# Projection, norms and first feed-forward tiles in two column halves, and three gate tiles first in the merge

## The chip, the cores and the metric

One core of a Trainium2 chip runs the whole program. The metric is the device time of one execution in microseconds (us); the median of three runs is taken. The engines are named as in the profile: PE (TensorE, matrix products; PEld its weight loads), DVE (VectorE), ACT (ScalarE), POOL (GpSimd) and SP (SyncE, which only starts transfers here). Each runs its own list of instructions in order, and they wait for each other by semaphores.

## The reference

One layer of a streaming encoder for 512 prompt positions and 32 sample positions, width 1024. The part that matters begins after the state-space scan (output `y`, 2048 wide) and the windowed attention (output `att`, 1024 wide):

```
g_ssm, g_att = split(sigmoid(gates))                # gates: columns of h @ w_in
merged = g_ssm * (y_ssm @ w_ssm_out) + g_att * (y_att @ w_att_out)
x  = x + g1 * rmsnorm(merged @ w_out, norm_mix_post)
hn = rmsnorm(x, norm_ffn_pre) * (1 + sc2) + sh2     # sc2, sh2, g2: silu(c) @ w_ada + b_ada
gate, up = split(hn @ w_ffn_in)                     # 2 x 2816 columns
gate = causal_dwconv(gate)                          # width 3
x  = x + g2 * rmsnorm((silu(gate) * up) @ w_ffn_out, norm_ffn_post)
```

`y_ssm` itself is a product with `silu(z)` followed by an RMS norm over each of 8 groups of 256 channels.

## The kernel before

Everything is held transposed: 128 channels on the partitions, and 548 columns (512 prompt positions, a gap of 4, 32 sample positions). A matrix product is built of tiles of 128 output channels. To keep fp32 accuracy, weights and activations are split into a high part (rounded) and a low part (the rest), and each product of a 128x128 block is three matmuls: high by high, high weight by low activation, low weight by high activation. Each is done for two halves of 274 columns, so a tile over 1024 input channels takes 8 x 2 x 3 = 48 matmuls. The helper `multiply` does that (L183), one block of 8 steps of input per weight tile.

Weights come as a stream of 512 KB tiles (class `Stream`): SP loads tile n into one of three raw slots (L139) once the tile three before it is split; ACT rounds it to `w_hi` (L155), POOL subtracts to get `w_lo` (L161). There are two slots for split tiles, so ACT can round tile n only when PE has done tile n-2, and POOL can subtract only after that. `w.used` counts the weight tiles that PE has done.

The stages, each closed by a barrier of all engines:

- **Merge** (L1426 to L1641). PE does the last attention gate tile G1 (of `hp`, the normalised input), then eight attention output tiles ("att tiles", of `hq`), then for each of the 8 output tiles one gate tile (of `hp`) and one state-space tile of two weight tiles (of `y`), then projection tile 0, whose steps wait for `mlo_s`. Beside the att tiles the groups of `y` are normalised. For a group g: SP loads it (`load_y`, L1448) into one of four buffers; ACT squares it (`square`, L1495); DVE adds its two halves (`add_squares`, L1548); PE sums over partitions with a product with ones (`sum_squares`, L1610); ACT takes the root (`y_root`, L1501); DVE inverts it (L1569) and scales both halves (L1573); ACT rounds them (`y_hi`, L1507); POOL subtracts (`y_lo`, L1477). Only after `y_lo(g)` may group g+4 be loaded into that buffer. DVE's `gated(m)` (L1555) takes att tile m out of PSUM; att tile m+2 waits for it by `m_s`. ACT's loop over m does the square and root of group m+1, then `y_hi(m-1)`, then rounds the weights of att tile m+2, which waits for att tile m. POOL's loop over m does `w_lo` of att tile m+2, then `y_lo(m-1)`. The sum of group m+1 stands in att tile m.
- **Projection and norms** (L1644 to L1808). Seven more projection tiles; ACT takes each out and squares it, DVE sums the squares (L1727). Then PE is given little: a norm (root, L1731), the residual (L1734, L1737), squares of the new x and their sum (L1765), the second norm (L1742), the modulated activation (L1751, L1753), its high part on ACT (L1717), its low part on POOL (L1677), and the first feed-forward tile step by step as the low parts come. The modulation rows (`w_ada`, L203) and their turning into columns (L210) stand between.
- **Feed-forward in** (L1814 to L1919). 44 tiles, gate and up in turn; ACT takes a gate tile out (L1866), DVE does the convolution and products (L1891 to L1906), which free the up tile's PSUM slot.
- **Feed-forward out** (L1929 on). 8 tiles of 22 steps, the last in two column parts, and the final norm.

Of the kernel before, what the change touches and what calls it, by code (L numbers as in the profile page):

```python
# [34 lines left out]
P = 128  # L35
# [43 lines left out]
def build_layer(nc, i, o, scratch):  # L79
# [9 lines left out]
    with top:  # L89
# [21 lines left out]
        class Stream:  # L111
# [4 lines left out]
            def __init__(self, stack, tag, sources, base, ready, following):  # L116
# [5 lines left out]
                self.block = 0  # L122

# [3 lines left out]
            def hl_slot(self, n):  # L127
                return (self.base + n) % HL_SLOTS
# [19 lines left out]
            def split_hi(self, act, n):  # L148
# [4 lines left out]
                if n >= HL_SLOTS:  # L153
                    act.wait_ge(self.used, n - HL_SLOTS + 1)  # L154
# [17 lines left out]
            def multiply(self, pe, out, hi, lo, first, last, done=None):  # L172
# [11 lines left out]
                if k == KB - 1:  # L184
                    mm.then_inc(self.used, 1)
                elif done is not None:
                    mm.then_inc(done, 1)
# [1217 lines left out]
        with ExitStack() as st:  # L1405

            G1, A0 = 0, 1
            N1 = A0 + KB
            src = [i["w_gate"][8 + KB - 1]] + [i["w_att"][m] for m in range(KB)]
            for m in range(KB):  # L1410
                src += [i["w_gate"][m], i["w_ssm"][2 * m], i["w_ssm"][2 * m + 1]]
# [5 lines left out]
            w = Stream(st, "m", src, NCH + GROUPS * GT + 1, True, [])  # L1417
            tmp = [sb(st, f"tmp{n}", [P, TW]) for n in range(3)]
# [7 lines left out]
            with ExitStack() as ms:  # L1426
# [6 lines left out]
                al = [th[:], tmp[2][:], yl[Y_SLOTS - 1][:, 0, :], yl[Y_SLOTS - 1][:, 1, :]]  # L1433
                snorm = sb(ms, "snorm", [P, 16])
                (in_c, yn_s, yhi_s, ylo_s, th_s, m_s, dve_s, ahi_s, alo_s, ev_s, sq_s, add_s, ss_s, root_s, rec_s,
                 mhi_s, mlo_s) = sems(
                    ms, "m_c m_yn m_yhi m_ylo m_th m_m m_dve m_ahi m_alo m_ev m_sq m_add m_ss m_root m_rec m_mhi m_mlo")
# [3 lines left out]
                def sum_slot(g):  # L1441
                    return slot(3 - g % 2)

                with nc.Block(no_gpsimd_drain=True) as block:
                    @block.sync
                    def _(sp):
                        def load_y(g):
                            sp.dma_start(flat(yl[g % Y_SLOTS]), scratch["y"][g * P:(g + 1) * P, :]).then_inc(in_y[g % Y_SLOTS], 16)  # L1448

                        load_y(0)  # L1450
                        for t in range(KB):
                            if t >= 4:
                                sp.wait_ge(alo_s, t - 3)
                            sp.dma_start(al[t % 4], scratch["att"][:, t, :]).then_inc(in_att[t % 4], 16)
                            if t == 3:
                                load_y(1)
                                sp.dma_start(snorm[:], i["ssm_norm"]).then_inc(in_c, 16)
                                w.load(sp, RAW_SLOTS)
                                load_y(2)
                        w.load(sp, RAW_SLOTS + 1)  # L1460
                        sp.wait_ge(alo_s, KB)
                        load_y(3)
                        w.load(sp, RAW_SLOTS + 2)
# [9 lines left out]
                    def _(pool):  # L1473
# [6 lines left out]
                        for n in range(A0 + 2):  # L1480
# [709 lines left out]
```

## Time and profile before

| | us |
|---|---|
| median of three runs (1433.67 to 1438.44) | 1434.98 |
| the profiled execution | 1436.78 |
| its span, first to last instruction | 1435.0 |
| PE busy in the span | 1339.5 |
| DVE, POOL, ACT busy | 809.9, 530.9, 508.1 |
| mean granted TensorE clock | 0.959 of full speed |

In the profile a row of the timeline gives its start, its duration, the engine (SPq is SP's queue), line, operation, output and input, and in brackets how long the engine had been idle before it and who ended that. A row of a table of stretches gives the stretch, its length, the busy time of each engine with its count of instructions, the granted clock (1.00 is full speed), and the share of the transfer engines and the GB/s. Matmul records overlap, so spacing and not duration tells the pace.

### The profile page before, as it was taken

How to read it: one execution, taken by the hardware profiler on the slowest of the kernel's cores; microseconds unless marked ns; L12 is line 12 of the kernel's file. 1: busy time of each engine (PE TensorE's matmuls, PEld its weight loads, DVE VectorE, ACT ScalarE, POOL GpSimd, SP SyncE). 2: the span in 40 equal slices, each digit the busy share in tenths (PEclk: the TensorE clock that was granted, in tenths of full speed). 3: DMA queues.
4: the chain of work that ended last, by engine and by line, in shares of the span. 5: the costliest groups of instructions: out<-in, count | busy, mean ns of one | idle time of the engine just before them, and what ended most of it. 6: DMA issues, size and time to landing. Idle time of an engine off the chain costs nothing. (4 is left out here: it accounts for less than half of the span.)

```text
span 1435.0 us, 24802 instructions
## 1 busy us (share of the span) xinstructions
PE 1339.5 (93%) x10265; PEld 1255.5 (87%) x10265; DVE 809.9 (56%) x1288; ACT 508.1 (35%) x879; POOL 530.9 (37%) x315
## 2 busy tenths in 40 slices
PE   4699998999999999998798999988999999999996
PEld 1489988899899999998788999974899999999996
DVE  1745316898898898894780000337466666660105
ACT  2212425455455455453441222332332233332221
POOL 0533322332332333332464443332344444443443
PEclk8699989999999999999899999998799999999998
DMA  8275414433433433334331222541222222222221
GB/s 364 99 265 134 122 53 140 126 95 117 138 102 117 129 112 116 117 100 170 101 106 59 88 89 89 205 187 40 75 89 89 88 84 83 87 90 88 82 81 63
DMA packets 74015, 164.31 MB, mean 115 GB/s; under 512 B 28240, under 2 KB 42352, under 8 KB 70432
## 3 DMA queue, kind: packets, MB, share of 16 engines
q1 hardware_dynamic: 73904, 162.74, 35.2%
q8 instruction: 81, 1.33, 0.4%
q14 instruction: 30, 0.25, 0.1%
HBM read 147.10 MB, written 16.07 MB: 114 GB/s over the span
## 5 line engine op out<-in xcount | busy, mean ns | idle before, releaser
L161 POOL TENSOR_TENSOR w_lo<-raw_w,w_hi 128x1024 fp32r<-128x1024 f32 x174 | 429.0, 2466 | 730.3 <-ACT w_hi L155 730.3
L183 PE MATMUL psum<-hp_hi,w_hi 128*128 128x274 f32 x1472 | 449.8, 306 | 22.4 <-POOL hp_lo L284 13.4
L183 PE MATMUL psum<-hp_lo,w_hi 128*128 128x274 f32 x1472 | 430.9, 293 | 0.0
L183 PE MATMUL psum<-hp_hi,w_lo 128*128 128x274 f32 x1472 | 430.2, 292 | 0.0
L155 ACT ACTIVATE w_hi<-raw_w 128x1024 fp32r<-128x1024 f32 x174 | 184.1, 1058 | 547.0 <-PE psum L183 502.1
L183 PEld LDWEIGHTS psum<-hp_hi,w_hi 128*128 128x128 f32 x1472 | 281.7, 191 | 36.5 <-POOL hp_lo L284 16.1
L183 PEld LDWEIGHTS psum<-hp_lo,w_hi 128*128 128x128 f32 x1472 | 284.5, 193 | 1.3
L183 PEld LDWEIGHTS psum<-hp_hi,w_lo 128*128 128x128 f32 x1472 | 282.7, 192 | 0.0
L183 PE MATMUL psum<-hq_hi,w_hi 128*128 128x274 f32 x832 | 248.7, 299 | 12.5 <-POOL hq_lo L1677 8.5
L183 PE MATMUL psum<-hq_hi,w_lo 128*128 128x274 f32 x832 | 245.5, 295 | 0.0
L183 PE MATMUL psum<-hq_lo,w_hi 128*128 128x274 f32 x832 | 244.2, 294 | 0.0
L183 PEld LDWEIGHTS psum<-hq_hi,w_hi 128*128 128x128 f32 x832 | 161.3, 194 | 16.3 <-POOL hq_lo L1677 11.6
L183 PEld LDWEIGHTS psum<-hq_lo,w_hi 128*128 128x128 f32 x832 | 162.4, 195 | 0.4
L183 PEld LDWEIGHTS psum<-hq_hi,w_lo 128*128 128x128 f32 x832 | 160.8, 193 | 0.0
L1096 DVE SCALAR_TENSOR_TENSOR cv<-raw,gp_all,cv 128x548 f32<-128x548 f32 x96 | 93.1, 976 | 14.2 <-ACT cv L978 12.2
L183 PE MATMUL psum<-y_hi,w_hi 128*128 128x274 f32 x256 | 75.4, 295 | 6.2 <-POOL y_lo L1477 6.2
L1588 DVE SCALAR_TENSOR_TENSOR tmp<-th,psum 128x548 f32<-128x548 f32 x8 | 5.8, 723 | 126.2 <-PE psum L183 126.2
L183 PE MATMUL psum<-y_lo,w_hi 128*128 128x274 f32 x256 | 75.1, 293 | 0.0
L183 PE MATMUL psum<-y_hi,w_lo 128*128 128x274 f32 x256 | 75.0, 293 | 0.0
L1891 DVE COPY fr<-fpar 128x2 f32<-128x2 f32 x22 | 41.2, 1874 | 58.9 <-ACT fr L1866 58.9
L1902 DVE SCALAR_TENSOR_TENSOR fs<-th,tmp 128x548 f32<-128x548 f32 x22 | 53.0, 2408 | 32.1 <-ACT th L1873 32.1
L1123 DVE TENSOR_SCALAR dec<-acs_b,tok_all 128x128 f32<-128x128 f32 (+1 forms) x160 | 66.1, 473 | 8.4 <-PE psum L1272 8.4
(263 smaller groups left out, 2033.0 us busy)
## 6 DMA issues: line engine op xcount, KB each, us to landing
raw_w<-in_w_grp SPq DMA_DIRECT2D x58, 512.0 KB, 3.8
raw_w<-in_w_ffn_in SPq DMA_DIRECT2D x44, 512.0 KB, 3.6
ada<-in_w_ada SPq DMA_DIRECT2D x12, 1024.0 KB, 20.6
raw_w<-in_w_ffn_out SPq DMA_DIRECT2D x22, 512.0 KB, 3.5
acs_b<-mem_acs SPq DMA_DIRECT2D x8, 1096.0 KB, 5.6
raw_w<-in_w_ssm SPq DMA_DIRECT2D x16, 512.0 KB, 3.5
ada_o<-in_w_ada SPq DMA_DIRECT2D x4, 2048.0 KB, 11.3
raw_w<-in_w_qkv SPq DMA_DIRECT2D x13, 512.0 KB, 4.9
```

The costliest lines, as they stand in the source:

```text
L155: act.activation(flat(w_hi[self.hl_slot(n)]), raw_w[self.raw_slot(n)][:], ACT.Copy).then_inc(self.hi_done, 1)
L161: eng.tensor_tensor(flat(w_lo[self.hl_slot(n)]), raw_w[self.raw_slot(n)][:], flat(w_hi[self.hl_slot(n)]).bitcast(F32), ALU.subtract).then_ ...
L183: mm = pe.matmul(out[:, h, :], w, x[:, cols], start=first and j == 0, stop=last and j == 2)
L1096: ins = dve.scalar_tensor_tensor(out=cv[:, t, :], in0=raw[:, t, 1 + k:1 + k + TW], scalar=par(g, GP_W + 4 * t + k, GP_W + 4 * t + k + 1), ...
L1123: ins = dve.tensor_scalar(dec[u % 2][0:L, r, 0:L], acs_b[0:L, r, c0:c0 + L], tok_all[0:L, g, c, 2, r:r + 1], 0.0, ALU.add, ALU.min)
L1588: link(dve, dve.scalar_tensor_tensor(out=halves(tmp[0][:]), in0=halves(th[:]), scalar=1.0, in1=slot(m % 2), op0=ALU.add, op1=ALU.mult))
L1891: link(dve, dve.tensor_copy(r[:, LEAD + S0 - 2:LEAD + S0], fpar[:, f, 4:6]))
L1902: dve.scalar_tensor_tensor(out=sl[f % 2][:], in0=th[:], scalar=1.0, in1=c[:], op0=ALU.add, op1=ALU.mult).then_inc(fsl_s, 1)
```

## The change

**Merge.** The gate tiles 0 and 1 are done right after G1, ahead of the att tiles, so that three gate tiles stand first; gate tile m+2 comes behind state-space tile m. The sum of group m+2 stands in att tile m (group 0's in gate tile 0, group 1's in gate tile 1). The steps of state-space tile 0 wait one by one for `ylo_s`. The orders of ACT and DVE are rewritten; POOL's loop over m and SP's loads of groups 4 to 7 stay as they were. Four att low parts wait for other buffers.

```
 # ACT
+w.split_hi(act, A0 + 1); gate_tanh(1, 2, slot(0)); att_hi(6); att_hi(7); y_root(1); square(2)
 for m in range(GROUPS + 1):
-    if m + 1 < GROUPS:
-        square(m + 1)
-        y_root(m + 1)
     if m >= 1:
         y_hi(m - 1)
     if m < GROUPS:
         w.split_hi(act, A0 + m + 2)
+    if m + 2 < GROUPS:
+        y_root(m + 2)
+    if m + 3 < GROUPS:
+        square(m + 3)
 # DVE (before: gated(m-1), add_squares(m+1), reciprocal(m), scaling(m))
+y_norm(0); att_lo(6); att_lo(7); y_reciprocal(1); y_norm(1); add_squares(2); add_squares(3)
+for g in range(2, GROUPS):
+    y_reciprocal(g)
+    if g + 2 < GROUPS:
+        add_squares(g + 2)
+    gated(g - 2)
+    y_norm(g)
 # PE
+tile(0, hp_hi, hp_lo)
+tile(1, hp_hi, hp_lo, 0, 2)
+pe.wait_ge(ev_s, 1)
+tile(0, hp_hi, hp_lo, 1, 4)
 for m in range(KB):
-    if m >= 2:
+    if m < 2:
+        pe.wait_ge(th_s, m + 1)
+    else:
         pe.wait_ge(m_s, m - 1)
     for k in range(KB):
         ...
-        if k == 4 and m + 1 < GROUPS:
-            sum_squares(m + 1)
+        if k == 3 and m + 2 < GROUPS:
+            sum_squares(m + 2)
```

**Projection and norms.** A helper `half` does the 24 matmuls of one tile for one column half. All eight projection tiles are done for the first half (tiles 0 and 1 at the end of the merge), then for the second in the order 2, 3, 4, 5, 0, 1, 6, 7, from weights that stay split in four extra slots (`wt`) and the two of `wx`, now allocated earlier. The norms, the residual and the modulated activation are done in half tiles, those of the first half beside the second pass of PE. Four feed-forward tiles (F0 to F0+3, before one) are done in this stage: first halves tile by tile, then the second halves of three of them interleaved step by step, then that of the fourth. The low part of the activation is on DVE (before POOL):

```
+def h_lo(c):
+    h, t = divmod(c, KB)
+    dve.wait_ge(hhi_s, c + 1)
+    dve.tensor_tensor(half_of(hq_lo[:, t, :], h), tmp[c % 3][:, 0:HW], half_of(hq_hi[:, t, :], h).bitcast(F32),
+                      ALU.subtract).then_inc(hlo_s, 1)
 ...
-pool.tensor_tensor(hq_lo[:, t, :], tmp[t % 3][:], hq_hi[:, t, :].bitcast(F32), ALU.subtract).then_inc(hlo_s, 1)
+for n in range(4):                       # PE, first halves
+    for k in range(KB):
+        if n == 0:
+            pe.wait_ge(hlo_s, k + 1)
+        w.half(pe, psum[:, ffn_bank(n), 0:HW], F0 + n, k, hq_hi, hq_lo, 0)
+        if n == 0 and k == 4:
+            out_squares(1)
 ...
+for k in range(KB):                      # PE, second halves
+    pe.wait_ge(hlo_s, KB + k + 1)
+    for n in range(3):
+        w.half(pe, psum[:, ffn_bank(n) + 1, 0:HW], F0 + n, k, hq_hi, hq_lo, 1, w.used)
```

The root's inverse and the turned columns are kept in PSUM; the transfers of x and `w_ada` are in halves.

**Feed-forward.** The stage begins with tile F0+4. From there four slots for split tiles are used in turn instead of two, so a weight tile is split three tiles ahead. The turning of the last modulation rows (gate2) moves into feed-forward out, behind its tile 1. The extra slot for the last weight tile goes.

## Rows read from the trace of the kernel before

**Rows 1.** The page: busy time by engine, and the clock in 40 slices.

```profile
PE 1339.5 (93%) x10265; PEld 1255.5 (87%) x10265; DVE 809.9 (56%) x1288; ACT 508.1 (35%) x879; POOL 530.9 (37%) x315
...
PEclk8699989999999999999899999998799999999998
```

**Rows 2.** Busy time by stretch: merge in two parts, norms, feed-forward in.

```profile
667.96:778.40 110.44, 89.76 (x610) 85.87 (x611) 63.12 (x48) 44.52 (x56) 53.30 (x28) 0.91 0.37 122
778.40:906.40 128.00, 128.00 (x1008) 128.00 (x1008) 14.29 (x18) 29.74 (x35) 52.08 (x21) 1.00 0.27 84
...
957.40:1017.80 60.40, 45.36 (x180) 26.29 (x181) 39.68 (x55) 17.57 (x26) 14.93 (x10) 0.75 0.09 24
...
1017.80:1260.00 242.20, 242.17 (x1897) 242.20 (x1898) 154.80 (x139) 75.60 (x100) 109.54 (x80) 0.99 0.29 90
```

**Rows 3.** Waits of PE, 660 to 785 us: total, times, longest.

```profile
PE psum L1610 <- DVE tmp L1548: 11.4, 7, 5.4
PE psum L183 <- POOL y_lo L1477: 6.2, 1, 6.2
```

**Rows 4.** Timeline of ACT, POOL, SP and DVE around att tile 2.

```profile
701.92 1.06 ACT L155 ACTIVATE w_hi<-raw_w 128x1024 fp32r<-128x1024 f32 x1 [0.52 <-PE psum L183]
...
712.41 1.12 ACT L1495 ACTIVATE ysq<-yl 128x1096 f32<-128x1096 f32 x1 [1.56 <-DMA yl<-mem_y]
...
703.06 2.52 POOL L161 TENSOR_TENSOR w_lo<-raw_w,w_hi 128x1024 fp32r<-128x1024 f32 x1 [5.35 <-ACT w_hi L155]
705.53 3.20 POOL L1477 TENSOR_TENSOR y_lo<-yl,y_hi 128x548 fp32r<-128x548 f32 x2
...
761.06 2.63 POOL L1477 TENSOR_TENSOR y_lo<-yl,y_hi 128x548 fp32r<-128x548 f32 x2
...
708.75 0.33 SPq L1448 DMA_DIRECT2D yl<-mem_y  x1
...
709.69 1.49 DVE L1573 SCALAR_TENSOR_TENSOR yl<-yl,snorm,y_rstd 128x548 f32<-128x548 f32 x2
711.10 0.72 DVE L1555 SCALAR_TENSOR_TENSOR mrg<-mrg,psum 128x548 f32<-128x548 f32 x1
713.57 1.78 DVE L1548 TENSOR_TENSOR tmp<-ysq 128x548 f32<-128x548 f32 x1 [1.75 <-ACT ysq L1495]
```

**Rows 5.** Groups by line, 660 to 770 us: table load and inverse.

```profile
L1501 ACT ACT_TABLE_LOAD x1 | 1.3, 1283 | 0.0
...
L1569 DVE RECIPROCAL y_rstd<-y_rstd 128x548 f32<-128x548 f32 x8 | 28.5, 3567 | 0.0
```

**Rows 6.** Stretches right after two idle times of PE (5.4 and 6.2 us).

```profile
688.00:693.20 5.20, 5.17 (x18) 4.69 (x19) 4.95 (x3) 0.72 (x1) 0.00 (x0) 0.50 0.23 88
...
763.70:769.40 5.70, 5.65 (x27) 5.65 (x28) 0.00 (x0) 0.00 (x0) 0.00 (x0) 0.56 0.03 12
```

**Rows 7.** Waits of PE, 905 to 1020 us.

```profile
PE psum L183 <- POOL hq_lo L1677: 8.5, 8, 3.2
```

**Rows 8.** Timeline of PE and DVE, end of merge to feed-forward.

```profile
912.98 0.39 PE L183 MATMUL psum<-hp_hi,w_hi 128*128 128x274 f32 x1 [1.05 <-DVE hp_lo L1579]
...
909.21 2.18 DVE L1590 TENSOR_TENSOR mrg<-mrg,tmp 128x548 f32<-128x548 f32 x1
...
991.59 0.76 DVE L1753 TENSOR_SCALAR tmp<-tmp,gain,mod 128x512 f32<-128x512 f32 x2
...
993.02 1.93 DVE L1753 TENSOR_SCALAR tmp<-tmp,gain,mod 128x512 f32<-128x512 f32 x2
...
1019.62 1.91 DVE L1882 TENSOR_SCALAR fpar<-fpar 128x88 f32<-128x88 f32 x1 [2.38 <-DMA fpar<-in_fpar]
```

**Rows 9.** A stretch of the projection with its transfer rate.

```profile
920.00:928.00 8.00, 8.00 (x66) 8.00 (x65) 1.82 (x1) 3.25 (x5) 2.40 (x1) 1.00 1.02 399
```

**Rows 10.** Groups by line and shape, 1380 to 1435 us: narrower DVE operations.

```profile
L2024 DVE TENSOR_TENSOR fo<-fo,psum 128x384 f32<-128x384 f32 x4 | 2.2, 542 | 0.0
...
L2024 DVE TENSOR_TENSOR fo<-fo,psum 128x164 f32<-128x164 f32 x4 | 1.2, 312 | 0.0
```

More of the change, by code:

```diff
@@ L186, in multiply, with half @@
                 elif done is not None:
+                    mm.then_inc(done, 1)
+            def half(self, pe, out, n, k, hi, lo, h, done=None):
+                if k == 0:
+                    self.wait_split(pe, n)
+                wh, wl = w_hi[self.hl_slot(n)][:, k, :], w_lo[self.hl_slot(n)][:, k, :]
+                for j, (w, x) in enumerate(((wh, hi), (wh, lo), (wl, hi))):
+                    mm = pe.matmul(out, w, x[:, k, h * HW:(h + 1) * HW], start=k == 0 and j == 0, stop=k == KB - 1 and j == 2)
+                if k == KB - 1 and done is not None:
                     mm.then_inc(done, 1)
@@ new lines, in _ @@
+                        w.split_hi(act, 1)
+                        square(0)
+                        att_hi(0)
+                        act.wait_ge(w.used, G1 + 1)
+                        act.activation(halves(mrg[:, KB - 1, :]), slot(0), ACT.Tanh, scale=0.5).then_inc(ev_s, 1)
+                        w.split_hi(act, 2)
+                        y_root(0)
+                        square(1)
+                        for t in range(1, 4):
+                            att_hi(t)
+                        w.split_hi(act, A0)
@@ new lines, in _ @@
+                        for m in range(KB):
+                            if m + 2 < KB:
+                                w.split_hi(act, O0 + m + 2)
+                            out_tile(m)
+                        row(0)
+                        out_root(0)
+                        w.split_hi(act, F0)
+                        out_tile(8)
+                        square(0)
+                        square(1)
+                        w.split_hi(act, F0 + 1)
+                        out_tile(9)
+                        square(2)
@@ L1761, in _ @@
+                        h_lo(15)
                     @block.tensor
                     def _(pe):
[L1763 to L1773 removed]
@@ L1792, in _, with sums @@
[L1792 to L1803 removed]
+                        def sums(bank, src, first, last):
+                            return pe.matmul(psum[:, bank, 0:HW], ones[:], src, start=first, stop=last)
@@ L1808, in _ @@
-                        turn(1, 7)
+                            w.half(pe, psum[:, ffn_bank(3) + 1, 0:HW], F0 + 3, k, hq_hi, hq_lo, 1, w.used)
+                        w.block = (F0 + 4) * KB
             tile_s, = sems(st, "z_tile")
```

619 lines of the change are left out of this document (408 added, 211 removed).

## The prediction, made before the changed kernel ran

> **What bounds the kernel now.** I read the page's first two parts first. PE is busy 1339.5 of 1435.0 us, so the time is PE's own work plus its idle and half-clock stretches, and the clock line dips in few slices [rows 1]. The table of stretches then says which stages hold them. In the second part of the merge and in feed-forward in PE is busy without a break at full clock: 128.0 us for 21 weight tiles, 6.1 us a tile of 48 matmuls, so 0.127 us a matmul [rows 2]. Nothing can be won there. The first part of the merge takes 110.4 us for 12 weight tiles (73.2 us) and 8 sums (0.83 us each, 6.6 us): 30.6 us are lost. In the norms stretch (60.4 us, clock 0.75, DVE busy 39.7) PE has one feed-forward tile, the modulation rows and the small sums, some 23 us: about 37 us are lost [rows 2]. The waits of PE name the owners: DVE's sums of squares and POOL's `y_lo` in the merge [rows 3], POOL's `hq_lo` behind the norms [rows 7]. The change addresses both places. The amount of matmul work stays (halves are the same 274-column matmuls, in another order), so everything hangs on the waits.
>
> **Merge, start.** Times are on the clock of this trace. G1 ends at 667.96 + 6.1 = 674.1. Gate tiles 0 and 1 with a sum each (6.9 us) end at 681.0 and 687.9; their waits are met (G1's tanh is now taken at 674.1). Att tile 0 runs its first four steps (3.05) to 691.0 and then meets the sum of group 2. That waits for `add_squares(2)`, which on DVE is behind the inverse and scaling of group 1; that is behind `y_root(1)`, and that on ACT behind the rounding for att tile 1, which waits for gate tile 1. From 687.9: rounding 1.06, tanh 0.63, two roundings of att 1.3, the change of the activation table 1.28 [rows 5], root 0.72, inverse 3.57 [rows 5], scaling 1.49 [rows 4], add 0.73, and small steps: 698.9. So PE is idle 7.9 us. After idle times of 5.4 and 6.2 us the trace shows PE at about half clock for 5.2 and 5.6 us [rows 6], a loss of some 2.7 us; I take 2.4 to 2.7 here. Att tile 0 ends at 705.3, att tile 1 (with 1.1 us wait for its sum) at 713.4.
>
> **Merge, att tiles 2 to 5: the step that decides.** Att tile 2 waits for `gated(0)`. DVE now has `add_squares(4)` ahead of `gated(0)`. The squares of group 4 need its load; the load needs `y_lo(0)`; POOL does that behind `w_lo` of att tile 3, whose rounding on ACT waits for att tile 1 to end. In the trace before this chain is there in full: PE ends att tile 1 at 701.8, ACT rounds at 701.92, POOL subtracts at 703.06, `y_lo(0)` at 705.53 for 3.20, SP issues the load at 708.75, ACT squares at 712.41 [rows 4]. Its cost was small since the square of group 4 was asked for one tile later and nothing else stood behind it: ACT waited 1.56. Now ACT asks for it right behind the rounding, and PE waits for the end of the chain. From the end of att tile 1: 6.95 to the issue (0.5 less, since with an idle DVE the pair takes 2.63 [rows 4]: 6.4), 3.66 for the load, 1.16 for the square, 0.73 for the add (1.78 only while POOL works beside it), 0.72 for `gated`, 0.2 for the hops: 12.9 us. The same holds for att tiles 3, 4 and 5 with groups 5, 6 and 7: `y_lo(m-1)` always stands behind `w_lo` of att tile m+2. Four stalls of 12.9 are 51.6. Each is longer than those behind which the clock fell, so each tile starts at half clock: 6.1 + 0.83 + 2.7 = 9.6 us, 38.5 for four. Att tile 5 ends at 713.4 + 51.6 + 38.5 = 803.5. Bounds for a stall: 4.5 if the load were there in time (rounding, root, square, add, `gated` remain in a row), 14.4 with the full 3.20 and the contended add; for the clock, 0 and 3.2 a tile.
>
> **Merge, end.** Att tile 6 needs no square (6.1). Att tile 7 waits 0.9 for DVE's inverse of group 7. They end at 816.6. State-space tile 0 starts 0.9 later behind `gated(7)`; its steps wait one by one, and only the last two are late (`y_lo(7)` is behind a `w_lo` that waits for its first half): 12.2 + 1.0, end 830.7. Before, the wait for `y_lo` was 6.2 [rows 3] and a slow restart followed. Then 20 weight tiles without a stall, 122.0 as in [rows 2]: 952.7. Before, the same work ended at 906.4. The merge costs **46.3 us more**.
>
> **Projection tile 0 and 1.** Step 7 of tile 0 waits for the last merged tile: in the trace until 912.98, with a wait of 1.05, since 42 matmuls stood ahead of it; the last add took 2.18 beside POOL [rows 8]. Now 21 matmuls stand ahead (2.7 us), so PE waits 3.9. With the second tile's half it ends at 916.4 (old clock), 2.4 later for the same work. The block change costs 0.4. Tile 2 is first rounded (1.06) and subtracted (2.4) there, and before that was hidden under tile 1: PE starts at 920.4, idle 3.6 to 4.0. Then six halves of 3.05 and two pieces of the rows (0.9 each), paced by POOL's 2.4 and by the transfers: weights 0.5 MB and 1 MB of `w_ada` a tile, at the 399 GB/s of [rows 9] 3.8 us for the first two, less later. With or without a slow restart (5.5 us for the first half) the first pass ends near 943.
>
> **Second pass and norms.** DVE's cost of a half tile, interpolated between 0.54 for 384 and 0.31 for 164 columns [rows 10]: 0.43. PE's second pass needs 8 x 3.05 = 24.4, rows 1.8, turning 1.8, nine sums of 0.41: 31.8 from 943, with stalls of 0.8 and 1.1 where ACT takes a tile out only behind the roundings, so 977. ACT and DVE finish the first half of the activation meanwhile: residual from 947 (1.0 a half tile), second inverse at 966.5, modulated tiles at 1.27 each with the low part on DVE, last at 977.5. First halves of four feed-forward tiles: 12.2, rows 3.7, eight sums 3.3, a stall of 1.1 at the sum of out squares and of 0.9 at the last squares of x, 998.5. DVE meanwhile does inverse 1.9, eight residuals of 1.25 and inverse 1.9 for the second half, to 996. Then eight modulated tiles of 1.5 (product 0.43, scaling of two parts 0.47, low part 0.43, hops 0.17), low parts from 998.5 to 1009, with PE (nine matmuls, 1.14) in step; the fourth tile's half is 3.05: 1013.2. What speaks for the low part on DVE: beside POOL's subtraction the pair of scalings took 1.93, alone 0.76 [rows 8]; if the 1.2 us were its own cost, the 16 half tiles would cost 16 x 0.5 = 8 us more, the upper bound. The lower bound is that PE is never late in the second pass, -2.
>
> **Feed-forward.** Before, this stage began at 1017.8 with one tile done; now at 1014.2 with four done. Its first tile waits for ACT's rounding and the first evacuation (1.8), to 1016.0, its second (1022.1) for DVE's first chain. That starts with the transfer of `fpar`, the scaling (1.91 beside POOL [rows 8]), convolution 2.3, tanh 0.7, two products 1.8, and POOL has two `w_lo` in a row beside it: 1025.3, a stall of 3.2. By then F0 to F0+4 are done; before, that point was 1017.8 + 4 x 6.1 = 1042.2. Gain 16.9. Off go 0.8 for the slow restart and 1.5 for the turning moved to the last stage, where PE is the bound: **14.6 us gained**. Bounds: 22 and 5. The scaling row also bears on a rule: an operation on 88 columns took 1.91 us and ended 0.05 after POOL's [rows 8].
>
> The Trainium skill (SBUF — State Buffer, Who interferes with whom) says that VectorE in a two-port mode or with two SBUF inputs and a GpSimd operation take a shared pair in turn, the second waiting for the whole of the first. By that rule the two `w_lo` side by side hold DVE's small copy up as I reckoned; without it the stall would be near 0.6 and the gain 17. The same rule speaks against the low part on VectorE only where POOL splits a weight tile, twice in this stage.
>
> **Sum.** 46.3 - 14.6 = +31.7 on the profiled 1436.8 (span 1435.0 and 1.8 around it): 1468.5. The median of the runs was 1.8 below that execution: **1467 us**.
>
> **Rivals.**
> - *The load is in time.* If group 4's load did not end the wait (some order of POOL that I read wrongly), a stall is 4.5: att tile 5 ends at 713.4 + 4 x (4.5 + 6.9) = 759, the rest of the merge follows at 908, +2, and the whole is 1422. It decides from a stall below 9 us on. For it: in the trace ACT's wait for the load was only 1.56 [rows 4]. Against it: the order of POOL and the slots are unchanged, and the sum is asked for a tile earlier. 5%.
> - *PE runs through.* All sums come in time, att tiles take 6.9: merge -17, norms -14.6, 1403. It needs DVE to do `gated(0)` ahead of the squares, against its order. 3%.
> - *The halves bring nothing.* DVE's small operations cost more than interpolated and ACT's order stops PE in the second pass, so that the norms gain 0 to 5: 1477 to 1484. For it: about 90 half operations on DVE with a fixed part of 0.14 each [rows 10]. 12%.
> - *The clock stays.* If a tile after a stall kept full speed, 1467 - 11 = 1456; if it stayed low for the whole tile, +10. Against the first: rows 6. 10%, inside the range.
>
> **Chances.** The chain of stalls holds in some form: 92%, of which the forecast with its own spread 70%. The range 1449 to 1483 takes the bounds of the stalls (-4 to +6 over four), the clock (-11 to +5) and the norms (-7 to +10), not added up. No change from this kernel's runs can be told below 0.3%, 4.3 us. Slower 0.91, the same 0.01, faster 0.08.
>
> **What would show it.** Right: four idle times of PE of 12 to 14 us, one before each of att tiles 2 to 5, ended by DVE's `gated`, with ACT waiting for a load of `y` before each, and the clock at half behind them; one of 8 us inside att tile 0 before a sum; then feed-forward in beginning some 43 us later than before, but with four tiles done. Wrong: the wait inside the att tiles under 9 us, or the norms stretch longer than before with PE idle over 15 us.

## The result, and the profile after

The changed kernel takes 1476.05 us (median of 4 runs, 1471.01 to 1477.20) against 1436.45 us for the kernel before (4 runs): the ratio is 1.027, 95% interval 1.0239 to 1.0302. It is slower, 9 us above the forecast and inside the range. The profiled execution has a span of 1475.4 us and took 1477.20.

The page, to be held against [rows 1]: busy time by engine, and TensorE's clock in 40 slices.

```profile
PE 1338.1 (91%) x10265; PEld 1261.2 (85%) x10265; DVE 799.2 (54%) x1343; ACT 514.7 (35%) x915; POOL 528.5 (36%) x309
...
PEclk7599989999999999999777999999999999999998
```

PE does the same work, with the same number of matmuls. The clock line has a new dip of three slices, some 110 us, in the first part of the merge. The stretches of the changed kernel, cut at the first matmul of the merge, of state-space tile 0, of the projection, and of the sixth feed-forward tile:

```profile
673.16:819.74 146.58, 85.35 (x560) 82.02 (x560) 60.61 (x46) 43.83 (x56) 45.82 (x25) 0.79 0.27 89
819.74:955.35 135.61, 134.91 (x1057) 134.48 (x1057) 14.32 (x18) 32.01 (x38) 59.69 (x26) 1.00 0.27 82
955.35:1080.36 125.01, 106.56 (x742) 94.77 (x741) 80.75 (x131) 47.35 (x94) 37.01 (x21) 0.96 0.42 154
1080.36:1475.40 395.04, 380.32 (x2952) 378.96 (x2952) 169.64 (x196) 110.04 (x143) 171.36 (x106) 0.98 0.25 80
```

The merge takes 282.2 us. In the trace of before it ran from 667.96 to 906.43, 238.5 us [rows 2]: 43.7 more. For the stretch from its end to the sixth feed-forward tile, whose first matmul is at 1043.83 there, and for the rest, the same view of before has these two rows:

```profile
906.43:1043.83 137.40, 120.83 (x758) 101.14 (x757) 69.87 (x82) 43.27 (x59) 45.92 (x27) 0.88 0.36 131
1043.83:1435.00 391.17, 376.44 (x2938) 375.08 (x2936) 186.89 (x187) 109.05 (x143) 165.23 (x108) 0.99 0.27 84
```

So that stretch is 12.4 us shorter, and what follows is 3.9 longer: the gate's modulation rows are turned there now, and the sixth tile itself takes 7.73 us in place of 6.09, at a granted clock of 0.78 behind PE's wait of 2.43. The merge began at 673.16 and not 667.96: 5.2 us in stages that the change doesn't touch. 5.2 + 43.7 - 12.4 + 3.9 = 40.4, the difference of the spans. The 5.2 are not counted as the change's: over the eleven experiments below, none of which edits the stages ahead of the merge, the merge began anywhere between 663.2 and 672.2. What decides it is open.

PE's waits from 670 to 960 us, against [rows 3]:

```profile
PE psum L188 <- DVE mrg L1642: 50.8, 5, 12.6
PE psum L1714 <- DVE tmp L1635: 10.5, 2, 9.3
...
PE psum L188 <- POOL y_lo L1535: 0.7, 2, 0.4
```

The first row is `gated`: four waits of 12.39 to 12.58 before att tiles 2 to 5, and one of 0.89 before state-space tile 0. The second is the sum of group 2 in att tile 0 (9.25) and that of group 3 (1.23). The wait for `y_lo`, 6.2 in [rows 3], is nearly gone. Timeline of the chain behind the end of att tile 1 (PE's last matmul ended at 720.17), which answers to [rows 4]:

```profile
720.27 1.06 ACT L160 ACTIVATE w_hi<-raw_w 128x1024 fp32r<-128x1024 f32 x1 [4.75 <-PE psum L188]
...
721.40 2.34 POOL L166 TENSOR_TENSOR w_lo<-raw_w,w_hi 128x1024 fp32r<-128x1024 f32 x1 [6.12 <-ACT w_hi L160]
723.70 2.63 POOL L1535 TENSOR_TENSOR y_lo<-yl,y_hi 128x548 fp32r<-128x548 f32 x2
...
726.36 0.33 SPq L1497 DMA_DIRECT2D yl<-mem_y  x1
...
730.00 1.12 ACT L1560 ACTIVATE ysq<-yl 128x1096 f32<-128x1096 f32 x1 [8.07 <-DMA yl<-mem_y]
...
731.15 0.73 DVE L1635 TENSOR_TENSOR tmp<-ysq 128x548 f32<-128x548 f32 x1 [11.80 <-ACT ysq L1560]
731.79 0.72 DVE L1642 SCALAR_TENSOR_TENSOR mrg<-mrg,psum 128x548 f32<-128x548 f32 x1
...
732.57 0.60 PE L188 MATMUL psum<-hq_hi,w_hi 128*128 128x274 f32 x1 [12.39 <-DVE mrg L1642]
```

Read it from the end: PE is released by `gated`, but `gated` was held by the add ahead of it in DVE's queue, the add by the square, the square by a load (8.07 of idle ACT, where before it was 1.56), and the load was issued 0.03 after `y_lo` let go of the buffer. A wait that names DVE is here a wait for a buffer that POOL holds. Right behind the first of these stalls, as in [rows 6], the granted clock of the stretch is 0.62, between its two levels of 1.2 and 2.4 GHz (behind the other three it is 0.71, 0.50 and 0.62):

```profile
732.57:737.70 5.13, 5.13 (x26) 5.09 (x27) 4.83 (x3) 0.00 (x0) 0.00 (x0) 0.62 0.00 0
```

PE's waits from 955 to 1095 us, against [rows 7]:

```profile
PE psum L200 <- POOL wt_lo L166: 5.0, 2, 4.0
PE psum L200 <- DVE hp_lo L1685: 3.7, 1, 3.7
PE psum L188 <- DVE fs L2199: 2.4, 1, 2.4
PE psum L2014 <- DVE osum L1937: 2.3, 1, 2.3
PE psum L188 <- ACT fr L2160: 2.2, 1, 2.2
```

The eight waits for `hq_lo` are gone. The 1.05 for the last merged tile [rows 8] is now 3.67, since half as many matmuls stand ahead of it.

### The profile page after: what moved, and what is told of

Read it like the earlier page. It is cut to its first block and busy times, and to the rows that moved or that the text cites. A ratio compares the mean times of both kernels' runs of the same rounds, so it can differ in the third digit from the quotient of the medians.

```text
span 1475.4 us, 24926 instructions
## 1 busy us (share of the span) xinstructions
PE 1338.1 (91%) x10265; PEld 1261.2 (85%) x10265; DVE 799.2 (54%) x1343; ACT 514.7 (35%) x915; POOL 528.5 (36%) x309
## 5 line engine op out<-in xcount | busy, mean ns | idle before, releaser
L166 POOL TENSOR_TENSOR w_lo<-raw_w,w_hi 128x1024 fp32r<-128x1024 f32 x135 | 336.6, 2495 | 630.8 <-ACT w_hi L160 630.8
L188 PE MATMUL psum<-hq_hi,w_hi 128*128 128x274 f32 x448 | 136.7, 305 | 54.5 <-DVE mrg L1642 49.9
L188 PEld LDWEIGHTS psum<-hq_hi,w_hi 128*128 128x128 f32 x448 | 89.0, 199 | 56.3 <-DVE mrg L1642 50.7
L188 PE MATMUL psum<-hq_hi,w_lo 128*128 128x274 f32 x448 | 133.8, 299 | 0.0
L188 PE MATMUL psum<-hq_lo,w_hi 128*128 128x274 f32 x448 | 133.4, 298 | 0.0
L166 POOL TENSOR_TENSOR wx_lo<-raw_w,wx_hi 128x1024 fp32r<-128x1024 f32 x32 | 76.9, 2405 | 108.1 <-ACT wx_hi L160 108.1
L188 PE MATMUL psum<-hq_hi,wx_lo 128*128 128x274 f32 x320 | 92.8, 290 | 0.0
L188 PE MATMUL psum<-hq_hi,wx_hi 128*128 128x274 f32 x320 | 92.7, 290 | 0.0
L188 PE MATMUL psum<-hq_lo,wx_hi 128*128 128x274 f32 x320 | 92.6, 289 | 0.0
L188 PEld LDWEIGHTS psum<-hq_lo,w_hi 128*128 128x128 f32 x448 | 89.4, 200 | 0.3
```

The source lines that it names most:

```text
L166: eng.tensor_tensor(flat(w_lo[self.hl_slot(n)]), raw_w[self.raw_slot(n)][:], flat(w_hi[self.hl_slot(n)]).bitcast(F32), ALU.subtract).then_ ...
L188: mm = pe.matmul(out[:, h, :], w, x[:, cols], start=first and j == 0, stop=last and j == 2)
```

## The experiments

All are changes to the changed kernel unless it is said otherwise. The place at which the merge starts moves by up to 10 us from one profiled execution to another, so each is read by stage too. This table is worked out from the first matmul of each stretch in every profiled execution; the last column is the median of all runs, 4 to 12 a kernel (us). The kernel before, run again beside each group of experiments, had medians of 1435.22 (e1 to e4), 1435.74 (e5 to e8) and 1435.57 (e9 to e11), and the ratios below are to those.

```
                                   merge starts   merge   to 6th FFN tile   rest    median
before                                 667.96     238.5       137.4         391.2   1436.45
changed                                673.16     282.2       125.0         395.1   1476.05
e1 gated first                         668.59     269.8       127.4         395.0   1459.89
e2 y_lo early                          667.81     250.4       127.0         395.1   1440.79
e3 merge reordered                     668.26     222.0       127.3         395.1   1413.40
e4 filler                              663.70     279.1       124.9         395.1   1464.65
e5 old merge                           664.43     236.0       127.2         395.1   1427.82
e6 low parts on POOL                   666.44     284.9       125.4         395.1   1471.32
e7 = e3 + low parts on POOL            665.30     222.0       128.7         393.6   1411.48
e8 = e3 + inverse in PSUM              663.17     212.6       127.0         395.1   1402.35
e9 sums in PSUM                        667.32     282.9       121.7         395.1   1469.61
e10 = e8 + sums in PSUM                672.18     213.1       124.5         393.6   1400.57
e11 = e10 + low parts on POOL          666.63     213.4       123.3         395.0   1400.12
```

**e1: `gated` ahead of the squares.** It takes the queueing away and leaves the late load.

```diff
                         for g in range(2, GROUPS):
                             y_reciprocal(g)
+                            gated(g - 2)
                             if g + 2 < GROUPS:
                                 add_squares(g + 2)
-                            gated(g - 2)
                             y_norm(g)
```

> The changed kernel with one pair swapped on DVE: gated(g-2) stands ahead of add_squares(g+2), so att tiles 2 to 5 no longer wait for the squares before they start. Theory A (the load of y groups 4 to 7, behind y_lo and w_lo, ends the stall): the idle time moves to the sum inside each of these tiles, behind its fourth step, and shrinks only by the 3.05 us of four steps and the 0.8 of gated: from 12.4 to about 8.6 us, four times 3.9 less, 1476 - 15 = 1460 us. Theory B (it is the order of gated and squares alone that costs): idle times of about 1 us are left, 1430 us or less.

Measured: 1459.89 us, ratio to before 1.0161 (1.0125 to 1.0196), where theory A had 1460. Part of that closeness is luck: the merge is 12.4 us shorter than in the changed kernel, not 15, and it began 4.6 us earlier in the profiled execution. PE's waits, 665 to 850 us:

```profile
PE psum L1714 <- DVE tmp L1635: 46.8, 6, 9.5
```

The stalls have moved from before the tiles to the sums inside them (8.71 to 9.52) and are about as long as before less the four steps and the `gated` that now run during them. Had DVE's order alone been the cause, they would have been about 1 us (theory B). The order decides where the wait is felt and what PE can do ahead of it; that the wait is for the load is what e2 tests.

**e2: `y_lo` early.** It leaves DVE's order and makes the load early: the rounding and the low part of group m are done one att tile sooner, ahead of the `w_lo` that waits for a weight slot.

```diff
-                            if m >= 1:
-                                y_lo(m - 1)
...
+                            if m < GROUPS:
+                                y_lo(m)
```

(and `y_hi(m)` for `y_hi(m - 1)` on ScalarE.)

> The changed kernel with y_hi and y_lo of each group one iteration earlier on ACT and POOL (y_lo(m) ahead of w_lo of att tile m+2), DVE's order as in the change. Theory A: the loads of groups 4 to 7 land before ACT asks for them; what is left before att tiles 2 to 5 is rounding, root, square, add and gated in a row, 4.4 us instead of 12.4; 32 us less, and up to 8 us more from the clock: 1436 to 1444 us. Theory B: the idle times stay at 12 us, 1476 us.

Measured: 1440.79 us, ratio 1.0043 (1.0026 to 1.006), merge 31.8 us shorter. PE's waits, 665 to 850 us:

```profile
PE psum L188 <- DVE mrg L1642: 20.3, 5, 4.9
PE psum L1714 <- DVE tmp L1635: 11.1, 2, 9.9
```

Four waits of 4.85 to 4.86 remain, where the prediction's rival "the load is in time" had reckoned 4.5: root, square, add and `gated` in a row behind the att tile. So the load was 7.6 of each 12.5 us; the rest is DVE's order, with the square ahead of `gated`. The shorter stalls did not bring the clock back: the four tiles behind them take 8.8 to 9.2 us, only 0.6 less in all than in the changed kernel, so of the "up to 8 us more from the clock" next to nothing came. The 9.9 in att tile 0 is untouched, as it must be: no load is late there.

**e3: the merge reordered.** Both edits, and DVE's order turned so that what PE waits for comes first: `gated(m-1)`, the squares of m+2, then inverse and scaling of m+1; the sum is asked for two steps later (k == 5); at the start the square of group 2 goes ahead of the root of group 1, and one load of a weight is issued sooner.

```diff
-                        for g in range(2, GROUPS):
-                            y_reciprocal(g)
-                            if g + 2 < GROUPS:
-                                add_squares(g + 2)
-                            gated(g - 2)
-                            y_norm(g)
-                        gated(KB - 2)
-                        gated(KB - 1)
+                        for m in range(1, KB + 1):
+                            gated(m - 1)
+                            if m + 2 < GROUPS:
+                                add_squares(m + 2)
+                            if m + 1 < GROUPS:
+                                y_reciprocal(m + 1)
+                                y_norm(m + 1)
...
-                                if k == 3 and m + 2 < GROUPS:
+                                if k == 5 and m + 2 < GROUPS:
```

> The changed kernel with its three gate tiles first, but y_hi and y_lo one iteration earlier, DVE in the order gated(m-1), squares(m+2), inverse and scaling (m+1), the square of group 2 ahead of the root of group 1, the sum in the att tiles behind step 6 instead of 4, and one att weight load ahead of two att loads. Theory A: no idle time over 1.5 us is left in att tiles 1 to 7, an att tile takes 7 us, and the stage from the start of G1 to the end of state-space tile 0 falls from 160 to about 92 us: 1476 - 65 = 1411 us, range 1402 to 1422, faster than the kernel before. Rival C (DVE itself is the bound of the att tiles, since its add takes 1.8 us beside POOL): 8.5 us a tile, 1424 us.

Measured: 1413.40 us (1412.19 to 1415.97), ratio 0.9844 (0.9814 to 0.9874): 1.6% faster than before. The merge takes 222.0 us, 60.2 less than in the changed kernel and 16.5 less than before; another 6.2 us by the traces lie behind it and are the halves'. The new tile order is thus compatible with a fast merge, once the other queues are turned with it. What it is worth by itself is not shown: no run has the old tile order with the low parts early and DVE's queue turned, and the five edits of e3 were not taken apart beyond e1 and e2. What is left is in DVE's timeline, beside POOL's:

```profile
713.04 3.56 DVE L1651 RECIPROCAL y_rstd<-y_rstd 128x548 f32<-128x548 f32 x1
716.64 3.64 DVE L1657 SCALAR_TENSOR_TENSOR yl<-yl,snorm,y_rstd 128x548 f32<-128x548 f32 x2
720.21 0.71 DVE L1642 SCALAR_TENSOR_TENSOR mrg<-mrg,psum 128x548 f32<-128x548 f32 x1
720.84 1.25 DVE L1635 TENSOR_TENSOR tmp<-ysq 128x548 f32<-128x548 f32 x1
...
717.14 2.55 POOL L166 TENSOR_TENSOR w_lo<-raw_w,w_hi 128x1024 fp32r<-128x1024 f32 x1 [1.45 <-ACT w_hi L160]
```

DVE is busy for 26.89 of the 26.99 us from 715.79 on: it has become the bound, 8.95 us an att tile (rival C had 8.5), and PE waits 1.55 to 2.62 at each of five sums. The two scalings take 3.64 where they took 1.49 in [rows 4].

**e4: filler.** 80 small matmuls of no use in each of the four stalls, to keep PE at work. The wait for `root_s` guards the bank that the filler overwrites.

```diff
+                                if m + 2 < GROUPS:
+                                    pe.wait_ge(root_s, m + 1)
+                                    for q in range(FILL):
+                                        pe.matmul(sum_slot(m + 2)[:, 0, :], hp_hi[:, 0, 0:P], hq_hi[:, 0, 0:HW], start=True, stop=True)
```

> The changed kernel with 80 filler matmuls (their result is overwritten by the next sum and goes nowhere) in each of the four idle times before att tiles 2 to 5; no wait is changed. They take 10 us and fit in 12.4. The clock theory: each att tile after a stall now runs at full clock, 6.9 instead of 9.1 us: 4 x 2.2 = 9 us less, 1467 us. Rival: the clock was not what made those tiles long, or the fillers hold others up: 1476 us or more.

Measured: 1464.65 us, ratio 1.0208 (1.017 to 1.0246). The number meets the expectation (1467), but in good part by luck: the profiled execution began its merge 9.5 us earlier than the changed kernel's, and the merge itself is only 3.1 us shorter. The four tiles took 4.5 us less together, and the stalls 1.3 more. The first two of the four starts behind the stalls (each with 2.5 to 2.7 us of idle PE left between filler and tile; the third, from 765.33, took 4.87 at a clock of 0.71, and the fourth, from 786.62, took 3.58 at 1.00):

```profile
723.56:728.70 5.14, 5.14 (x27) 5.06 (x27) 4.83 (x3) 0.00 (x0) 0.00 (x0) 0.67 0.01 3
745.31:748.90 3.59, 3.59 (x26) 3.53 (x27) 3.59 (x3) 0.00 (x0) 0.00 (x0) 1.00 0.02 5
```

Two of four ran at full clock, the others didn't. The same 26 or 27 matmuls take 3.6 us at full clock and 4.9 to 5.1 in the others: what the clock costs a tile is 1.3 to 1.6 us in its first half, and 2.2 on the mean of the changed kernel's four tiles (36.5 us against four of 6.1 for a tile and 0.83 for its sum). The whole tiles of e4 took 8.8, 7.3, 8.5 and 7.3 us. Why every second one fell back is open.

**e5: the old merge.** The projection and norms of the change behind the merge of before, which measures the second half of the change alone. (The diff to the kernel before is the change without its merge: tile order, DVE's and PE's loops of the merge stay as they were.)

```diff
-                            w.multiply(pe, slot(0), hp_hi[:, k, :], hp_lo[:, k, :], k == 0, k == KB - 1)
+                            w.half(pe, psum[:, 0, 0:HW], O0, k, hp_hi, hp_lo, 0, w.used)
+                        for k in range(KB):
+                            w.half(pe, psum[:, 2, 0:HW], O0 + 1, k, hp_hi, hp_lo, 0, w.used)
```

> The merge as before (its order of source tiles, eight full gate and feature tiles in the old sequence, the old places of the low parts on GpSimd), with the projection, the norms and the first feed-forward tiles in two halves as in the changed kernel. It measures the second half of the change by itself. Theory A (the trace after, where the stretch from the end of the merge to the fifth feed-forward tile is 10.8 us shorter than before and the turning of gate tile 2 costs 2.2 back): 1435.2 - 8.6, about 1427, range 1423 to 1430, and the difference of the changed kernel to it, about 49 less 5 of the start stage that moves from run to run, is the price of the new merge. By the prediction's own sum (14.6 gained) it would be 1421. Rival B (the halves bring nothing where the merge ends at the old place, since what they gain is then lost to waits for weights): 1433 to 1437.

Measured: 1427.82 us, ratio 0.9953 (0.9931 to 0.9974), 7.9 us below before's median of 1435.74 in the same group of runs, 6.8 by the ratio. The halves do gain, 6.8 to 7.9 us here (6.3 behind the merge by the traces, 8.5 in the changed kernel), and not 14.6, and the changed kernel's merge costs 46.2 over this one's by the traces (282.2 - 236.0). The rival "the halves bring nothing" falls.

**e6 and e7: low parts on POOL.** The 16 half-tile subtractions go back to GpSimd, in the changed kernel and in e3.

```diff
                         for n in range(2, KB + 4):
                             w.split_lo(pool, O0 + n)
+                        for c in range(KB):
+                            h_lo(c)
                         w.split_lo(pool, F0 + 4)
                         w.split_lo(pool, F0 + 5)
+                        for c in range(KB, 2 * KB):
+                            h_lo(c)
```

> The changed kernel with one edit undone: the low parts of the normalised activations (16 half tiles) are made by GpSimd again, eight ahead of its weight halves of the second pass and eight behind, in place of VectorE. Theory A: VectorE's low part of a half tile took 0.44 us and the chain in which they stand was paced by 1.35 us per half tile; with 16 of them gone from VectorE and GpSimd's needing about 1.5 to 1.6 us each at half the width of the old 3.2 us ones, the pace of the second half goes to about 1.6, so 8 x 0.25 = 2 us slower, 1 to 4 over the changed kernel, 1477 to 1480. Rival B: GpSimd has room and VectorE is the engine that paces the chain (it also holds the wait for the shared port), so the time falls by 1 to 3 us, 1473 to 1475.

> The version with the reordered merge (1413.4 us) with the same edit, the low parts of the normalised activations on GpSimd. The stretch behind the merge is the same as in the changed kernel, so both theories expect of it what they expect of the changed kernel: A 1414 to 1417, B 1410 to 1412. A different sign here than there would say that the place of the merge's end against the weight loads decides, not the engine.

Measured: 1471.32 (ratio 1.0249, 1.0227 to 1.0271) and 1411.48 (0.9831, 0.9812 to 0.985): the intervals overlap those of their partners, and by stage the sum of the two columns behind the merge is 0.4 us more and 0.1 us less. Theory A (slower) falls in both. The medians lie 4.7 and 1.9 us below their partners', on rival B's side, and e7's is inside its 1410 to 1412; but the profiled executions began their merge 6.7 and 3.0 us earlier than their partners and gained next to nothing behind it, so that agreement is luck. No difference that can be told is left. Rows show why. The pace of the second half is 1.35 us a half tile in either. With the low part on DVE (changed kernel):

```profile
1054.17 0.43 DVE L1965 TENSOR_TENSOR tmp<-mrg,psum 128x274 f32<-128x274 f32 x1
1054.64 0.61 DVE L1968 TENSOR_SCALAR tmp<-tmp,gain,mod 128x238 f32<-128x238 f32 x2
1055.17 0.43 DVE L1957 TENSOR_TENSOR hq_lo<-tmp,hq_hi 128x274 fp32r<-128x274 f32 x1
1055.53 0.43 DVE L1965 TENSOR_TENSOR tmp<-mrg,psum 128x274 f32<-128x274 f32 x1
```

and with it on POOL (e6):

```profile
1053.14 0.43 DVE L1972 TENSOR_TENSOR tmp<-mrg,psum 128x274 f32<-128x274 f32 x1
1053.60 0.97 DVE L1975 TENSOR_SCALAR tmp<-tmp,gain,mod 128x238 f32<-128x238 f32 x2
1054.49 0.42 DVE L1972 TENSOR_TENSOR tmp<-mrg,psum 128x274 f32<-128x274 f32 x1
...
1053.77 0.77 POOL L1830 TENSOR_TENSOR hq_lo<-tmp,hq_hi 128x274 fp32r<-128x274 f32 x1 [0.58 <-ACT hq_hi L1885]
```

DVE is busy end to end in both. The subtraction of 0.43 that left it came back as 0.36 more in the pair of scalings: the first piece starts 0.17 ahead of POOL's operation and keeps its 0.41, and the second, of 32 columns, takes 0.65 in place of 0.30 and ends at 1054.57, 0.04 behind POOL's.

**e8: the inverse in PSUM.** e3 with DVE's inverse written to the bank of the group's sum, so that the scaling has one operand in SBUF and not two.

```diff
-                            dve.reciprocal(rs[:, g % 2, :], rs[:, g % 2, :]).then_inc(rec_s, 1)
+                            dve.reciprocal(sum_slot(g), halves(rs[:, g % 2, :])).then_inc(rec_s, 1)
...
-                                dve.scalar_tensor_tensor(out=y, in0=y, scalar=snorm[:, 2 * g + t:2 * g + t + 1], in1=rs[:, g % 2, :],
+                                dve.scalar_tensor_tensor(out=halves(y), in0=halves(y), scalar=snorm[:, 2 * g + t:2 * g + t + 1], in1=sum_slot(g),
```

(PE's next sum into that bank waits for the scaling in place of the root.)

> The version with the reordered merge (1413.4 us), with the inverse root of a group written to the bank of its sum instead of to SBUF, and read from there by the two scalings of the group, which so have one operand in SBUF and one in PSUM. In that version the scaling took 3.64 us and each sum waited 1.55 to 2.62 us behind VectorE, 9.2 us in five waits. Theory C (VectorE is the bound of that merge, and its long scalings are long because GpSimd works beside them on the same access to SBUF): the scaling falls to 1.5 to 1.9 us, the five waits go, the attention tiles fall from 8.95 to 7.5 to 8.5 us, 1400 to 1410, about 1405. Rival D (the length of the scaling is its own, two inputs of 544 columns in whatever memory): 3.6 us still, 1413 within 2.

Measured: 1402.35 us (1399.61 to 1405.23), ratio 0.9775 (0.9756 to 0.9795), merge 9.4 us shorter than in e3. Timeline of DVE and POOL at a like place:

```profile
722.02 1.48 DVE L1657 SCALAR_TENSOR_TENSOR yl<-yl,snorm,psum 128x548 f32<-128x548 f32 x2
...
724.08 1.44 DVE L1635 TENSOR_TENSOR tmp<-ysq 128x548 f32<-128x548 f32 x1
...
722.51 2.42 POOL L166 TENSOR_TENSOR w_lo<-raw_w,w_hi 128x1024 fp32r<-128x1024 f32 x1 [1.48 <-ACT w_hi L160]
```

POOL's subtraction runs across the scalings again, and they take 1.48. So the 3.64 was not their own length, and rival D falls. The waits at the sums fall from 9.2 in five to 2.1 in two, an att tile takes 7.02, and the clock of this stretch is 1.00.

**e9 to e11: the sums of squares in PSUM.** In the projection, twelve of the fourteen additions of a square get their running sum in the bank that later takes the sum over partitions.

```diff
-                            total = half_of(out_sum, h)
-                            dve.tensor_tensor(total, sqo[(c - 1) % 2] if j == 1 else total, sqo[c % 2], ALU.add).then_inc(add_s, 1)
+                            part = psum[:, O_BANK[h], 0:HW]
+                            total = half_of(out_sum, h) if j == KB - 1 else part
+                            dve.tensor_tensor(total, sqo[(c - 1) % 2] if j == 1 else part, sqo[c % 2], ALU.add).then_inc(add_s, 1)
```

> The changed kernel with one edit in the projection: the running sum of the squared output tiles of a column half (VectorE, 14 additions) is kept in the PSUM bank that later takes the sum over partitions, and only the last addition of a half writes to SBUF. So 12 of the 14 additions have at most one operand or result more in SBUF than the new square. Theory A (additions between two SBUF operands take 2.4 us where GpSimd's weight halves run beside them and 0.43 alone, and that is what makes the first pass, the second pass and the squares before the turning late): the six long ones shrink to 0.43 to 0.5; only what ended a wait of TensorE pays: the 2.28 before the squares of the second half keeps its last addition in SBUF, so it stays, and the residuals and modulated tiles in the chain of the first half come 2 to 5 us earlier; 1 to 4 us faster than the changed kernel, 1471 to 1475. Rival B (these additions are behind TensorE anyway): within 1 us of it, 1475 to 1477.

> The version with the reordered merge and the inverse in PSUM (1402.4 us) with the same edit of the sums of squares. Theory A: 1398 to 1401; rival B: 1401 to 1403.

> As the last, with the low parts of the normalised activations on GpSimd. In the pair with them on GpSimd the half tiles of the second half came at 1.35 us each, just as with them on VectorE, so neither engine paces them and the chain of VectorE's multiply, its two affine pieces and ScalarE's copy does. Expected: the same as the run before it within 1 us; a gain of 2 or more would say that the 0.44 us of VectorE per half tile are on the path after all.

Measured: e9 1469.61 (ratio 1.024, 1.0219 to 1.0262), e10 1400.57 (0.9761, 0.9737 to 0.9784), e11 1400.12 (0.9761, 0.9739 to 0.9782). By the two columns behind the merge the edit is worth 3.2 us in e9 and 4.0 in e10 (where 1.5 of it is the sixth feed-forward tile, which took 6.2 us and not 7.7 behind a wait of 0.9 and not 2.4); moving the low parts on top of it costs 0.2, so again nothing. Groups of DVE in the changed kernel (955 to 1080 us):

```profile
L1937 DVE TENSOR_TENSOR osum<-osum,th 128x274 f32<-128x274 f32 x12 | 17.3, 1444 | 10.6 <-ACT th L1845 10.3
```

and in e9 (850 to 1090 us):

```profile
L1938 DVE TENSOR_TENSOR psum<-th 128x274 f32<-128x274 f32 x2 | 4.9, 2448 | 12.0 <-ACT th L1845 12.0
L1938 DVE TENSOR_TENSOR psum<-psum,th 128x274 f32<-128x274 f32 x10 | 4.5, 449 | 14.4 <-ACT th L1845 14.3
...
L1938 DVE TENSOR_TENSOR osum<-psum,th 128x274 f32<-128x274 f32 x2 | 0.9, 444 | 4.2 <-ACT th L1845 4.2
```

The additions with one input in PSUM take 0.45; the two that still have both in SBUF take 2.45, although their result goes to PSUM. In e9 these two began 0.24 and 0.25 behind the start of a GpSimd subtraction of 2.4 us, and five of the short ones began 0.24 to 0.25 behind the start of such a one, and kept 0.45. PE's wait before the squares of the second half went from 2.28 to 0.3; the expectation had that one stay, on the view that the last addition's result in SBUF would hold it. It doesn't: what counts is where the inputs are.

## Why the prediction was right, and where it was off

The likeliest case came true: four stalls before att tiles 2 to 5, ended by `gated`, with ACT waiting for a load before each.

- *Merge, start.* 7.9 us of idle PE were forecast in att tile 0, it was 9.25. Att tile 1 ended 47.0 us after the merge began, 45.4 forecast. The forecast had ScalarE round the weights of att tile 1 as soon as gate tile 1 ended; ScalarE waited 3.58 for the load of these weights, until 695.29, 1.9 after PE's end of gate tile 1 at 693.4.
- *The stalls.* 12.9 forecast, 12.4 to 12.6 measured; 51.6 against 49.9 for four. e1 and e2 show both halves of the mechanism: take the queueing away and the stall is felt at the sum, take the late load away and 4.86 is left.
- *The clock.* 2.7 us a tile forecast, 2.2 measured by the tiles (9.0, 8.65, 9.8 and 9.0 us). That it exists is shown by e4's two tiles of 7.3 us at full clock, 1.3 to 2.5 less than the changed kernel's, but the filler did not bring it back each time.
- *Merge, end.* As forecast (0.89 before state-space tile 0, 0.7 in its steps). The merge is 43.7 longer, 46.3 forecast: +1.6 at the start, -1.7 stalls, -2.0 clock, -0.5 behind.
- *Projection, norms and feed-forward in: mis-sized.* -14.6 forecast, -8.5 measured (-12.4 and +3.9). The forecast put the sixth feed-forward tile of before at 1042.2, four tiles of 6.1 behind the stage's begin; in the trace it starts at 1043.83, since the four took 26.0 at a clock of 0.93. For what is lost later it had 2.3 and not 3.9: the slow sixth tile of the changed kernel costs 1.6, not 0.8. These two cancel, which is luck.

  The 6.1 that are missing lie between the merge and the sixth tile, 125.0 where 118.9 were reckoned. The first waits were right (3.67 for 3.9, 4.04 for 3.6 to 4.0), and the two at the end nearly so (2.20 where the block change and the evacuation made 2.8, 2.43 for 3.2); the last came as reckoned, from a copy of two columns on VectorE that took 2.27 beside GpSimd's two `w_lo`, 0.17 in the trace of before. The first pass ended 2.7 us later than reckoned, with the clock at 0.89 in its first 30 us; e9 leaves it as long (39.3 us in both), so VectorE's additions are not the cause there. The second pass and the norms, up to the end of the fourth tile, took 4.4 more, and what follows up to the sixth tile 1.1 less.

  **The term that was mis-sized**: the forecast gave every half-tile operation of VectorE its width's duration of 0.43, by interpolation from [rows 10], but an addition of two SBUF tiles that begins while GpSimd splits a weight lasts until GpSimd is done. Of the changed kernel:

```profile
1032.76 2.35 POOL L166 TENSOR_TENSOR w_lo<-raw_w,w_hi 128x1024 fp32r<-128x1024 f32 x1 [13.15 <-ACT w_hi L160]
...
1033.00 2.40 DVE L1937 TENSOR_TENSOR osum<-osum,th 128x274 f32<-128x274 f32 x1 [0.46 <-ACT th L1845]
```

 It ended at 1035.40, 0.29 after POOL's. e9 takes the second input out of SBUF and gets 3.3 of the 6.1 us back, 2.0 of them in the wait that went from 2.28 to 0.3. The rest (the first pass with its lower clock, and a wait of PE of 1.62 for ScalarE's copy of a modulation row, which the forecast lacked) was not tried by itself. The rows for it stood in the forecast: [rows 8] have 2.18 and [rows 4] 1.78 beside 0.72, and it used them only at single places.
- *The untouched stages.* 5.2 us of the profiled difference, which no forecast from one trace could hold. Together: 31.7 - 2.6 + 6.1 + 5.2 = 40.4. So of the 8.7 us between the forecast for the profiled execution (1468.5) and its 1477.2, 5.2 lie ahead of the change, and in the rest two misses of opposite sign, -2.6 and +6.1, partly cancel. Feed-forward in, which was to begin some 43 us later, begins 53.7 later by its first matmul (1071.57 against 1017.83), 48.5 without the 5.2.

On the low part on VectorE the forecast took both ends as small; e6, e7 and e11 show it to be worth nothing either way.

The Trainium skill (SBUF — State Buffer, Who interferes with whom) says that VectorE's instruction with at most one SBUF input, outside its two-port modes, does not contend with GpSimd, while one with two contends with a GpSimd instruction that reads SBUF, since its second input comes through the shared read interface. The traces agree: 1.48 against 3.64 for the scalings (e8 and e3), 0.45 against 2.45 for the additions (e9). It also says that a `tensor_scalar` can take a two-port mode and then contends. The pair of them in e6 took 0.97 against 0.61, the piece that started second ending with GpSimd's operation, which agrees.

## What to carry to other kernels

When work is moved to an earlier place in one engine's queue, ask of everything queued behind it whether it now waits for the moved operation's inputs, down to who holds the buffer that the input is loaded into; here one square asked for a tile earlier cost four stalls of 12.5 us, and the same tile order with the other queues turned is 22 us faster than the kernel before (e3), some 6 of them from the halves, and 33 with the inverse in PSUM (e8). Where VectorE works beside GpSimd, price each VectorE operation by its operands' places: in these runs one with two SBUF inputs lasted until GpSimd's operation was done (2.4 us for 0.43), and one with an input in PSUM kept its own duration. Compare stages, not totals, when an effect of a few microseconds is looked for.

## What was not expected of the hardware

- An addition from SBUF and SBUF into PSUM is held up by GpSimd (2.45 us, twice in e9), one from PSUM and SBUF into SBUF is not (0.44, beginning 0.25 us after a GpSimd subtraction of 2.37 us). Of e9:

```profile
1028.02 0.44 DVE L1938 TENSOR_TENSOR osum<-psum,th 128x274 f32<-128x274 f32 x1 [0.45 <-ACT th L1845]
...
1027.77 2.37 POOL L166 TENSOR_TENSOR w_lo<-raw_w,w_hi 128x1024 fp32r<-128x1024 f32 x1 [13.26 <-ACT w_hi L160]
```

- The same kernel stages ahead of the merge took anywhere from 663.2 to 673.2 us over the changed kernel and its eleven variants. In the changed kernel the clock of the first 73 us was 0.68, in e11 0.84 (merge begun at 666.6) and in e8 0.74 (663.2), so this clock alone doesn't order them. What sets it is open.
- With filler in the stalls, the clock behind a rest of 2.5 to 2.7 us of idle PE was 0.67, 1.00, 0.71 and 1.00 in the four tiles, in order of time.
- The sixth feed-forward tile took 7.73 us at a clock of 0.78 behind a wait of PE of 2.43 (changed kernel), and 6.20 and 6.22 at 1.00 behind waits of 0.86 and 0.92 (e10, e7).
